# Queries and keys of the softmax heads with tokens on the partitions through norm and rotation, and the low-rank columns inside the value projection

### What is the reference?

```python
def rms_norm(x, g):
    y = xf * lax.rsqrt(jnp.mean(xf * xf, axis=-1, keepdims=True) + NORM_EPS)
    return (y * g.astype(jnp.float32)).astype(x.dtype)

def partial_rotary(x, pos):          # ROT_DIM = 16 of the 64 columns of a head
    half = ROT_DIM // 2
    ...
    rot = jnp.concatenate([x1 * cos - x2 * sin, x2 * cos + x1 * sin], axis=-1)
    return jnp.concatenate([rot.astype(x.dtype), x[..., ROT_DIM:]], axis=-1)

for l in range(DEPTH):
    h = rms_norm(x, attn_norm_g[l])
    proj = h @ w_in[l]
    (a_q, a_k, a_v, a_g, a_lr, b_q, b_k, b_v, c_q, c_f, c_i, c_g) = jnp.split(proj, offs, axis=-1)
    log_alpha = jax.nn.log_sigmoid((a_lr @ gla_gk_w2[l] + gla_gk_b[l])) / GLA_GATE_TAU
    o_a = gated_linear_chunked(a_q ..., a_k, a_v, log_alpha)
    ...
    mq = partial_rotary(rms_norm(heads(b_q, MOBA_HEADS), moba_qnorm_g[l]), pos)
    mk = partial_rotary(rms_norm(heads(b_k, MOBA_HEADS), moba_knorm_g[l]), pos)
    o_b = moba_attention(mq, mk, heads(b_v, MOBA_HEADS))
    ...
    x = x + mix @ w_out[l]
    x = x + hierarchical_moe(rms_norm(x, ffn_norm_g[l]), ...)
```

### What was edited?

B's queries and keys are projected with tokens on the partitions (512 columns to a matmul). ScalarE squares them, VectorE sums each head's 64 squares by a reduction, and ScalarE takes Ln and Exp of 16 values a partition. VectorE multiplies by the result and rotates 16 columns of each head with a table that has the gains in it. Then TensorE transposes the 128 x 128 blocks, and ScalarE copies them out with the gain of the other columns as its scale. The 16 low-rank columns are projected in one matmul with A's values and transposed by themselves. The swap matmuls and the square sums of queries and keys as matmuls are gone, the order of the units changes (14 instead of 16), and so do the PSUM banks, the waits and the points where weight chunks are asked for.

```diff
--- before.py
+++ after.py
+UNITS = 14
+LAST_UNIT = [2, 1, 10, 6, 8, 12, 13]
+COPIED = [0, 1, 2, 3, 4, 9, 11, 10, 12, 13]
...
-    cos, sin = np.ones((P, SEQ)), np.zeros((P, SEQ))
-    for m in range(P):
-        if d[m] < 16:
-            cos[m] = np.cos(ang[:, d[m] % 8])
-            sin[m] = np.sin(ang[:, d[m] % 8])
-    add("cos", cos)
-    add("sin", sin)
+    cos, sin = (f(ang).reshape(NT, P, 8).transpose(1, 0, 2) for f in (np.cos, np.sin))
+    add("rotary", np.concatenate([cos, cos, -sin, sin], axis=2))
...
+        for k, (c, name) in enumerate(((P_QN, "moba_qnorm_g"), (P_KN, "moba_knorm_g"))):
+            g = a[name][l]
+            put(l, c, np.tile(np.concatenate([np.ones(ROT, np.float32), g[ROT:]]), P // HEAD)[:, None])
+            put(l, P_ROT + 2 * ROT * k, np.tile(np.concatenate([g[:ROT], g[ROT // 2:ROT], g[:ROT // 2]]), (P, 1)))
...
-        sq_qk = view(n_buf, 0, 2, 2 * SEQ)
-        rs_qk = view(n_buf, 4 * SEQ, 2, 2 * SEQ)
+        sq_qk = view(n_buf, 0, NT, MOBA_HEADS * HEAD)
+        qk_tok = [view(n_buf, i * NT * MOBA_HEADS * HEAD, NT, MOBA_HEADS * HEAD) for i in (1, 0)]
+        rot_t = [view(mqk_buf, (4 + i) * SEQ, NT, MOBA_HEADS * ROT) for i in range(2)]
...
-        unit_bank = (0, 1, 2, 3, 0, 1, 2, 3, 0, 1, 2, 1, 0, 3, 2, 0)
-        ss_bank, rot_bank = (3, 0, 2, 3, 6, 7), (1, 2, 0, 1)
+        unit_bank = (1, 4, 0, 3, 1, 2, 3, 0, 1, 2, 1, 0, 2, 0)
+        lr_bank, ss_bank, qt_bank = 2, (6, 7), ((3, 0), (2, 3))
+
+        def copied(engine, l, u):
+
+            engine.wait_ge(s_ev.sem, s_ev.at(l, COPIED.index(u) + 1))
...
-                unit_done(LAST_UNIT[IN_AQ])
-                load_attention(OUT_23)
+                unit_done(LAST_UNIT[IN_AV])
+                load_attention(OUT_01)
                 unit_done(LAST_UNIT[IN_BQ])
                 load_expert(0, 0, 3)
                 unit_done(LAST_UNIT[IN_BK])
                 load_expert(0, 0, 4)
-                unit_done(LAST_UNIT[IN_AV])
-                load_attention(OUT_01)
+                unit_done(LAST_UNIT[IN_AQ])
+                load_attention(OUT_23)
...
-            def project_t(u, j, f0, tiles, width=P):
+            def project_t(u, j, f0, tiles):
 
                 w = ring_slot(j, CHUNK_ELEMS[j] // KC)
-                for i in range(tiles):
+                for i in tiles:
                     for c in range(KC):
-                        last = mm(banks[0:width, unit_bank[u], i * SEQ:(i + 1) * SEQ], w[:, c, f0 + i * P:f0 + i * P + width],
+                        last = mm(banks[:, unit_bank[u], i * SEQ:(i + 1) * SEQ], w[:, c, f0 + i * P:f0 + (i + 1) * P],
                                   h_t[:, c, :], start=c == 0, stop=c == KC - 1)
                 return last
 
-            def project_tok(u, t_list, j, f0, n):
+            def project_tok(bank, i, t, j, f0, n):
 
                 w = ring_slot(j, CHUNK_ELEMS[j] // KC)
-                for i, t in enumerate(t_list):
-                    for c in range(KC):
-                        last = mm(banks[:, unit_bank[u], i * n:(i + 1) * n], h_t[:, c, t * P:(t + 1) * P],
-                                  w[:, c, f0:f0 + n], start=c == 0, stop=c == KC - 1)
+                for c in range(KC):
+                    last = mm(banks[:, bank, i * n:(i + 1) * n], h_t[:, c, t * P:(t + 1) * P],
+                              w[:, c, f0:f0 + n], start=c == 0, stop=c == KC - 1)
                 return last
+
+            def turn_low_rank(l):
+                pe.wait_ge(s_lrt.sem, s_lrt.at(l, 1))
+                for t in range(NT):
+                    last = nc.tensor.transpose(banks[0:LOWRANK, lr_bank, t * P:(t + 1) * P], lr_tok[:, t, :], ident)
+                s_lrx.by(last)
+
+            def turn_qk(l, g):
+
+                pe.wait_ge(s_rot.sem, s_rot.at(l, g + 1))
+                if g == 0:
+                    pe.wait_ge(s_nrm.sem, s_nrm.at(l, 2))
+                else:
+                    copied(pe, l, 9)
+                    pe.wait_ge(s_mqk.sem, s_mqk.at(l, 1))
+                for i in range(4):
+                    for t in range(NT):
+                        c0 = (i % 2) * SEQ + t * P
+                        last = nc.tensor.transpose(banks[:, qt_bank[g][i // 2], c0:c0 + P], qk_tok[g][:, t, i * P:(i + 1) * P], ident)
+                s_qt.by(last)
...
-                if g == 0:
-                    pe.wait_ge(s_ev.sem, s_ev.at(l, 8))
-                elif g == 1:
-                    pe.wait_ge(s_ev.sem, s_ev.at(l, 9))
-                elif g == 2:
-                    pe.wait_ge(s_ev.sem, s_ev.at(l, 11))
-                elif g == 3:
-                    pe.wait_ge(s_hs.sem, s_hs.at(l, 1))
-                else:
-                    pe.wait_ge(s_stx.sem, s_stx.at(l, 4))
-                src = (sq_qk if g < 4 else sq_lin)[:, g % 2]
-                s_ss.by(mm(banks[:, ss_bank[g], :], head_ones, src, start=True, stop=True))
-
-            def swap_halves(l, g):
-                src = (mq, mk)[g // 2][:, (g % 2) * 2:(g % 2) * 2 + 2, :].rearrange("p a b -> p (a b)")
-                pe.wait_ge(s_nrm.sem, s_nrm.at(l, g + 1))
-                if g == 0:
-                    pe.wait_ge(s_ev.sem, s_ev.at(l, 12))
-                elif g == 1:
-                    pe.wait_ge(s_hs.sem, s_hs.at(l, 3))
-                elif g == 2:
-                    pe.wait_ge(s_ev.sem, s_ev.at(l, 13))
-                else:
-                    pe.wait_ge(s_mqk.sem, s_mqk.at(l, 1))
-                s_rot.by(mm(banks[:, rot_bank[g], :], swap, src, start=True, stop=True))
+                pe.wait_ge(s_stx.sem, s_stx.at(l, 4))
+                s_ss.by(mm(banks[:, ss_bank[g], :], head_ones, sq_lin[:, g], start=True, stop=True))
...
-                units = [
-                    (IN_CQ, lambda u: project_t(u, IN_CQ, 0, 2)),
...
+
+                def project(u, parts=range(2)):
+
+                    if u == 0:
+                        chunk_in(l, IN_CQ)
+                        last = project_t(u, IN_CQ, 256, parts)
+                    elif u == 1:
+                        chunk_in(l, IN_AV)
+                        for t in range(NT):
+                            last = project_tok(unit_bank[u] + t, 0, t, IN_AV, 0, 256 + LOWRANK)
+                    elif u == 2:
+                        last = project_t(u, IN_CQ, 0, parts)
+                    elif u == 3:
+                        chunk_in(l, IN_AQ)
+                        last = project_t(u, IN_AQ, 0, parts)
+                    elif u == 4:
                         pe.wait_ge(s_flow.sem, s_flow.at(l, 1))
-                        pe.wait_ge(s_ev.sem, s_ev.at(l, 3))
-                        pe.wait_ge(s_par, 16)
...
+                        copied(pe, l, 0)
+                        pe.wait_ge(s_lrc.sem, s_lrc.at(l, 1))
+                        if l == 0:
+                            pe.wait_ge(s_par, 16)
+                        last = mm(banks[:, unit_bank[u], 0:SEQ], pcol(l, P_W2, P, LOWRANK), lr_t[0:LOWRANK, :], start=True, stop=True)
+                    elif u == 5:
+                        chunk_in(l, IN_BQ)
+                        pe.wait_ge(s_lrc.sem, s_lrc.at(l, 1))
+                        last = project_tok(unit_bank[u], 0, 0, IN_BQ, 0, 512)
+                    elif u == 6:
+                        copied(pe, l, 3)
+                        last = project_tok(unit_bank[u], 0, 1, IN_BQ, 0, 512)
+                    elif u == 7:
+                        chunk_in(l, IN_BK)
+                        copied(pe, l, 2)
+                        last = project_tok(unit_bank[u], 0, 0, IN_BK, 0, 512)
+                    elif u == 8:
+                        copied(pe, l, 4)
+                        last = project_tok(unit_bank[u], 0, 1, IN_BK, 0, 512)
+                    elif u == 9:
+                        chunk_in(l, IN_CI)
+                        pe.wait_ge(s_nrm.sem, s_nrm.at(l, 1))
+                        for t in range(NT):
+                            last = project_tok(unit_bank[u], t, t, IN_CI, 0, 256)
+                    elif u == 10:
+                        pe.wait_ge(s_nrm.sem, s_nrm.at(l, 2))
+                        last = project_t(u, IN_AQ, 256, parts)
+                    elif u == 11:
+                        chunk_in(l, IN_BV)
                         pe.wait_ge(s_mqk.sem, s_mqk.at(l, 2))
-                    if u == 15:
+                        last = project_tok(unit_bank[u], 0, 0, IN_BV, 0, 512)
+                    elif u == 12:
+                        pe.wait_ge(s_mqk.sem, s_mqk.at(l, 3))
+                        last = project_t(u, IN_CI, 256, parts)
+                    else:
                         pe.wait_ge(s_mtc.sem, s_mtc.at(l, 1))
-                    last = work_of(u)
-                    s_pj.by(last)
-
-                for u in range(6):
+                        last = project_tok(unit_bank[u], 0, 1, IN_BV, 0, 512)
+                    if parts[-1] == 1:
+                        s_pj.by(last)
+
+                for u in range(3):
                     project(u)
+                turn_low_rank(l)
```

(228 more changed lines are left out.)

85 lines of the change are left out of this document (14 added, 71 removed).

### What does the profiler show before the change?

One profiled execution on the slowest core, in us unless ns is written; L12 is line 12 of the kernel. 1 busy time (PEld: TensorE's weight loads), 2 busy tenths in 40 slices (PEclk: granted clock), 3 DMA queues, 4 the chain that ended last, 5 costly groups with the idle time before them and its releaser, 6 DMA issues.

```text
span 810.5 us, 12654 instructions
## 1 busy us (share of the span) xinstructions
PE 760.7 (94%) x5440; PEld 451.2 (56%) x5440; DVE 226.2 (28%) x535; ACT 226.6 (28%) x410; POOL 21.4 (3%) x30
## 2 busy tenths in 40 slices
PE   4999998997999999999789999999799999999995
PEld 4788855884444344434267887558654444344431
DVE  3135386314101010100321734861321101011104
ACT  4241677433001011001142419673401101101010
POOL 0001000000000000000000100000000000000010
PEclk9999999997999999999999999999889999999999
DMA  9925502865999999999894362229659999999995
GB/s 377 420 107 209 209 2 104 332 238 213 422 420 421 421 421 420 421 420 421 350 429 195 148 261 106 77 82 385 275 207 420 422 420 421 421 404 424 419 420 218
DMA packets 34012, 253.32 MB, mean 313 GB/s; under 512 B 3253, under 2 KB 3381, under 8 KB 7088
## 3 DMA queue, kind: packets, MB, share of 16 engines
q1 hardware_dynamic: 29280, 239.21, 72.0%
q0 software_dynamic: 4256, 12.04, 3.8%
q10 hardware_dynamic: 432, 1.42, 0.4%
HBM read 247.97 MB, written 12.58 MB: 321 GB/s over the span
## 4 chain that ended last, share of the span: by engine, by line
PE 71%; DMA 13%; ACT 7%; DVE 6%; issue 2%; SPq 0%; DVEq 0%; ACTq 0%
PE banks L909 21%; PE banks L557 15%; PE banks L936 12%; DMA ring<-in_w_exp_down_dram 12%; PE banks L861 7%; PE banks L699 7%; PE banks L566 2%; ACT L1069 2%; DMA ring<-in_mixer_weights_dram 1%; PE banks L596 1%; PE banks L951 1%; ACT att_buf L1126 1%; PE banks L720 1%; ACT n_buf L1069 1%; ACT L1072 1%
## 5 line engine op out<-in xcount | busy, mean ns | idle before, releaser
L557 PE MATMUL banks<-work,ring 128*128 128x256 f32 (+1 forms) x608 | 136.4, 384 | 4.2 <-DMA ring<-in_mixer_weights_dram 2.0
L557 PEld LDWEIGHTS banks<-work,ring 128*128 128x128 f32 (+1 forms) x608 | 112.7, 187 | 26.6 <-issue 6.1
L936 PE MATMUL banks<-ring,work 128*64 128x512 f32 x512 | 114.3, 596 | 8.3 <-DMA ring<-in_w_exp_down_dram 7.4
L909 PE MATMUL banks<-ring,work 128*64 128x512 f32 x512 | 111.6, 594 | 0.1
L909 PE MATMUL banks<-att_buf,work 128*64 128x512 f32 x384 | 84.2, 594 | 0.0
L861 PEld LDWEIGHTS banks<-work,n_buf 128*128 128x128 f32 x512 | 64.7, 202 | 25.0 <-issue 22.7
L936 PEld LDWEIGHTS banks<-ring,work 128*64 128x64 f32 x512 | 35.0, 137 | 75.3 <-issue 62.7
L861 PE MATMUL banks<-work,n_buf 128*128 128x128 f32 x512 | 73.0, 294 | 2.1 <-DVE work L1444 2.1
L909 PEld LDWEIGHTS banks<-ring,work 128*64 128x64 f32 x512 | 36.2, 137 | 69.5 <-issue 68.7
L1550 DVE TENSOR_TENSOR work<-work,banks 128x512 f32<-128x512 f32 x16 | 11.0, 687 | 198.2 <-PE banks L909 198.2
L1505 DVE TENSOR_TENSOR work<-banks,par_all 128x512 f32<-128x512 f32 x32 | 22.1, 692 | 149.9 <-PE banks L861 149.9
(11 more groups left out here) (212 smaller groups left out, 631.0 us busy)
## 6 DMA issues: line engine op xcount, KB each, us to landing
ring<-in_w_exp_down_dram SPq DMA_DIRECT2D x32, 2048.0 KB, 16.3
ring<-in_mixer_weights_dram SPq DMA_DIRECT2D x16, 2048.0 KB, 13.4
ring<-in_w_exp_up_dram SPq DMA_DIRECT2D x16, 2048.0 KB, 17.7
att_buf<-in_w_exp_gate_dram SPq DMA_DIRECT2D x16, 2048.0 KB, 18.3
ring<-in_w_exp_gate_dram SPq DMA_DIRECT2D x16, 2048.0 KB, 14.7
att_buf<-in_w_exp_up_dram SPq DMA_DIRECT2D x8, 2048.0 KB, 19.3
work<-in_w_exp_up_dram SPq DMA_DIRECT2D x8, 2048.0 KB, 22.6
y_rows<-in_consts_dram POOLq DMA_DIRECT2D x8, 512.0 KB, 9.9
```

What stands on the lines that cost most here:

```text
L557: last = mm(banks[0:width, unit_bank[u], i * SEQ:(i + 1) * SEQ], w[:, c, f0 + i * P:f0 + i * P + width], h_t[:, c, :], start=c == 0, stop= ...
L909: last = mm(banks[r0:r0 + SLOTS, bank, :], xg[:, row, r0:r0 + SLOTS], w[:, e, c, :], start=j % 2 == 0 and c == 0, stop=j % 2 == 1 and c == ...
L936: last = mm(banks[r0:r0 + SLOTS, 5 + nh, :], hid_t[:, row, r0:r0 + SLOTS], w[:, e, c, nh * 512:(nh + 1) * 512], start=row == 0, stop=row = ...
```

### What were the times without the change?

| | us |
|---|---|
| time, median of 3 (lowest, highest) | 815.49 (814.28, 816.25) |
| time of the profiled execution | 812.54 |
| its span | 810.5 |
| TensorE matmul busy | 760.7 (94%) |
| VectorE busy | 226.2 (28%) |
| ScalarE busy | 226.6 (28%) |
| DMA, mean over the span | 313 GB/s |

### What was expected?

TensorE was taken to bound each layer's projection stretch: 9.6 us less work per layer, less a new wait of 1 to 3 us, leaves about 7.5 us, twice 15 to 16 us, giving 800 us, range 795 to 808.

### Did it help?

Change in run time: -2.5%.

The changed kernel takes 795.95 us (median of 4 runs, 795.46 to 796.27) against 815.1 us for the kernel before in the same comparison: 19.2 us less, a ratio of 0.9751 with a 95% interval of 0.9727 to 0.9775. The forecast was 800 us, with a range of 795 to 808.

The account below looks back on a forecast made before the run.

Parts of the forecast that it names:

- The bound: In each layer's projection stretch TensorE is the bound: in layer 1 busy 8.91, then 10.00 of 10 us, up to cross scores.
- Both lines have to shrink: In the projection stretch ScalarE and VectorE are nearly as full as TensorE, so their work must shrink too, and it does.
- The step that failed is the waits: First query transposes also need the keys normed; TensorE was estimated to stand there 1 to 3 us per layer.
- One term of TensorE's sum: Four swap matmuls (4.3 us) and four square sums of queries and keys (4.3 us) go from each layer's projection stretch.
- The gain reached the end: Expert weight loads, released by the projection stretch's progress, move ahead with it, so 15 to 16 us reach the end.
- The way to the other side: Sums, norms and transposes across three engines stall TensorE over 10 us per layer, ending about 820 us; slower given 0.07.

### Why the prediction had the cause right and the size of the gain too small

The forecast was 800 us, a gain of 15 to 16; measured were 795.95 us, a gain of 19.2.

**The bound was named rightly, and it is the main cause.** The forecast said that TensorE bounds the stretch from the projections to the first softmax scores, so that the matmuls taken out are the gain. The stretch shortened from 111.3 to 101.9 us in layer 0 and from 110.7 to 102.3 in layer 1, and TensorE's busy time in it by 8.4 and 6.5 us (8.8 with a slower clock in layer 1 counted, below). Eight matmuls of 128x512 put back into each layer of the changed kernel brought the time to 805.12 us, 9.2 more. The separate low-rank projection put back alone brought it to 804.79 us, 8.8 more. The two were not put back together, and the 18 transposes a layer that the change adds stayed in, so these 18.0 us are no account of the 19.2; they show that TensorE's work sets the time here. With 10.2 us of ScalarE work put back into each layer (four Ln, four Exp of full size, four table loads) the time was 795.02 us, no rise at all, and with that and the eight matmuls it was 805.03 us. Over the whole span ScalarE lost twice the busy time that TensorE lost (26 against 13 us), and it is not what the gain is made of. For the old order no run shows that, but its trace sets a bound: TensorE stood idle for 2.1 us of layer 0's stretch and 3.1 of layer 1's, and less work on the other engines, by itself, can give back no more than that.

**"Both lines have to shrink": open.** The forecast held ScalarE to be nearly as full as TensorE, so that its work had to go too. In the kernel before, ScalarE was busy 9.86 of 10 us at one place, and from 487.5 us to the first scores at 523.5 the chain of waits ran through ScalarE and VectorE alone, while TensorE was busy 34.1 of those 36 us: they ended together. Whether the matmuls taken out of the kernel before, with its ScalarE work left as it was, would have given the same was not run. The order of units changed too, and in the new order ScalarE is busy only about 36% of the stretch.

**The step that failed is the waits.** The forecast took off about 2 us a layer for a new wait, from an estimate of 1 to 3 us: the first transposes of the queries stand behind the norm of the keys. That wait is there, but it is 0.9 us. And the forecast put at nothing the waits that the kernel before had and that went with the old order: in each layer 1.1 us at the scores of one distance of the linear heads, and 0.8 us ahead of the first softmax scores, behind the last rotation on VectorE. In layer 1 0.9 us without a named releaser went as well; in a second profile of the kernel before that one was 0.3 us. So TensorE's idle time in the stretch did not grow by 2 us: it fell by 1.0 us in layer 0 and by 1.9 in layer 1.

**One term of TensorE's sum was too large, which hid a part of that.** The forecast had TensorE's work 9.6 us a layer shorter: 8.6 for four swap matmuls and four square sums, 3.6 for the separate low-rank projection, 0.4 for queries and keys, less 2.6 for transposes and 0.4 for wider value matmuls. The low-rank projection cost 3.56 us when it was put back, the transposes take 2.3, and queries and keys went from 28.6 to 28.3 us. But the 8.6 us are the sum of busy times that overlap their neighbours. So stands a square sum in the kernel before (start us, us):

```profile
489.70 1.12 PE L637 MATMUL banks<-n_buf,cst 128*128 128x512 f32 x2
490.66 7.07 PE L566 MATMUL banks<-ring,work 128*128 128x256 f32 x32
```

It is busy for 1.12 us, but the next group starts 0.96 us behind its start. Eight such matmuls put back cost 6.8 to 7.0 us in a layer. With 7 in place of 8.6 the sum is 8.0 us, and the trace shows 8.4 and, at equal clock, 8.8.

**The two errors together.** Forecast were 9.6 - 2, about 7.5 us a layer. In layer 0 it was 8.4 less busy and 1.0 less idle, 9.4 us. In layer 1, 110.72 us became 102.31, 8.4 us, though 2.3 us of the changed stretch are its first unit at a lower clock (9.23 us against 6.92 for a like unit later): 10.7 us at equal clock. In layer 0 the first unit was slow in both kernels. The waits alone would have put the forecast further off, by about 3 us in layer 0 and 4 in layer 1; the 1.6 us of the too large term took a part back, which is luck.

**The gain reached the end, less what the clock took.** The forecast said that the expert loads are released by the progress of this stretch and move ahead with it. From the first expert matmul to the end of the last DMA wait of layer 0 the two kernels need 203.58 and 204.31 us, so the weight stream kept its length. What was lost in the traces came behind that wait: the same 16 records took 3.68 us before and 5.38 after, eight transposes 1.11 and 1.69, and the first projection unit 2.3 us more. Windows of 388.4, 402.4 and 405.4 us in the changed kernel (the seventh column of figures is the granted clock):

```profile
388.40:393.90 5.50, 5.35 (x16) 1.46 (x16) 4.49 (x4) 0.00 (x0) 0.00 (x0) 0.69 0.53 182
402.40:404.20 1.80, 1.67 (x8) 1.27 (x8) 1.46 (x3) 0.73 (x4) 0.00 (x0) 0.60 0.95 410
405.40:412.40 7.00, 7.00 (x23) 5.87 (x24) 0.00 (x0) 1.17 (x1) 0.00 (x0) 0.70 1.00 426
```

In the first profile of the kernel before, the same three places ran at 1.00. At the end of layer 1 the last 16 records again took 5.37 us, against 3.68. That is one reason why the spans show 16.0 us and the medians of the times 19.2: the profiled execution of the kernel before was 2.6 us below its median. A second profile of it, of 813.2 us, had longer times in some of these places too, and against it the span fell by 18.7 us. What the clock costs in a usual execution of either kernel was not taken apart.

**The way to the other side did not come.** The chain of sums, norms and transposes over three engines was to stall TensorE over 10 us a layer; it stalled it 0.9 us.

### What carries over to other kernels?

Where two engines end together, look at how full each is between the same two marks, not at which one the chain of waits names. Here the engine at 97 to 99% was the one whose work was worth taking out, and work put back on either engine of the changed kernel told them apart; it does not tell what one of them alone would have given in the old order. When a change reorders a stretch, list the old order's waits as a gain beside the new order's waits as a cost. Price a short matmul by the start of the next one, not by its busy time, which overlaps its neighbours: eight of them showed 8.6 us and cost 7. A norm over columns that lie on the free axis took one reduction (1.2 us for all queries) and Ln and Exp on 16 columns (0.31 and 0.22 us); with the columns on the partitions it took, for each half of the queries, a matmul with ones of 512 columns and Ln and Exp of 512 columns (0.69 and 0.63 us). And a small projection that shares its input cost little as extra columns of a neighbour: the unit with 16 columns more took 7.33 us, where units without them took 6.9 to 7.1, and two transposes of 0.2 us in all came with it, against 3.56 us for the projection by itself.

### What did the runs show of the hardware that was not expected?

Eight matmuls with 16 weight columns (128*16 weights, 256 tokens) took 3.56 us, a 128-column unit of 16 such matmuls 7.10 us: by matmul 0.445 and 0.444 us. Between 16 and 128 weight columns made no difference here, at the same 256 columns streamed.

Behind a wait for DMA, TensorE's mean granted clock differed from execution to execution of the same program. The last 16 expert records, right behind such a wait, took 3.68 us at a granted clock of 1.00 in one profile of the kernel before, 5.02 at 0.73 in the other, and 6.67 at 0.55 in the kernel with the low-rank projection put back:

```profile
798.10:801.90 3.80, 3.65 (x16) 1.06 (x16) 3.39 (x4) 0.00 (x0) 0.00 (x0) 1.00 0.14 56
```

```profile
799.40:804.60 5.20, 4.99 (x16) 1.39 (x16) 4.69 (x4) 0.02 (x1) 0.00 (x0) 0.73 0.15 58
```

```profile
788.50:795.30 6.80, 6.64 (x16) 1.72 (x16) 4.34 (x4) 0.00 (x0) 0.00 (x0) 0.55 0.10 40
```

These means lie between the two levels of the clock: 1.00 is the full one, 2.4 GHz, and 0.50, which is 1.2 GHz, shows in the first 4 us of the changed kernel's layer 1:

```profile
405.40:409.40 4.00, 4.00 (x10) 3.20 (x11) 0.00 (x0) 1.17 (x1) 0.00 (x0) 0.50 0.97 418
```

With two such places in a launch and the first units of a layer behind one of them, a single profile of this program can be 3 us off its median. One slow place stays open: in layer 0 of the changed kernel the first unit took 8.96 us, 2.0 more than like units later, though the granted clock of its first 4 us reads 1.00.
